# A decoder step on one core: sample-state loads issued by GpSimd, state stores moved behind the last block moves, one weight slab moved behind the key-block stores

## The chip, the core and the metric

The kernel runs on one core of a Trainium2 chip. A core has a matrix engine (TensorE, PE in the rows, with its weight loads as PEld), a vector engine (VectorE, DVE), a scalar engine (ScalarE, ACT), a general engine (GpSimd, POOL) and a sync engine (SyncE, SP) that only issues transfers. Transfers are issued by SP, ACT or POOL and are carried by 16 DMA engines that all issuers share. The metric is the device time of one launch in microseconds (us).

## The reference, cut to what matters

One layer of a hybrid decoder for one prompt of 512 tokens and 8 sample sequences of 4 tokens: an input projection, two token-mixing branches (gated DeltaNet and forgetting attention), a gated merge, an output projection, and a mixture of 64 experts. The change lies in the gated DeltaNet branch:

```python
lmat = beta[..., :, None] * jnp.einsum('nbhik,nbhjk->nbhij', k, k) * dec_strict
sol = lax.linalg.triangular_solve(lmat, rhs, left_side=True, lower=True, unit_diagonal=True)
...
def step(s, xs):
    w1c, w2c, qgc, aqkc, kdc, glc = xs
    u = w1c - jnp.einsum('bhck,bhkv->bhcv', w2c, s)
    o = jnp.einsum('bhck,bhkv->bhcv', qgc, s) + jnp.einsum('bhij,bhjv->bhiv', aqkc, u)
    s = glc[..., None, None] * s + jnp.einsum('bhck,bhcv->bhkv', kdc, u)
    return s, o
```

The prompt goes through this in chunks of 64 tokens. The samples go through the same recurrence token by token, from a given state `state_ssm` (8 sequences x 8 heads x 64 x 64, 1 MB); the states after it are an output, `ssm_sample`.

## The kernel before, in words

The program is a row of blocks, and each block ends when every engine has reached its end. In the block of the change ("the DeltaNet block", lines 1371 to 1781) the 512 prompt tokens are four tiles t = 0 to 3 of 128 tokens (two chunks). Per tile:

- TensorE and VectorE make the decayed key products `LT` (`keys_and_decays`; done at semaphore `lt_done`, L1519/L1520).
- SP stores the 16x16 diagonal blocks of `LT` to memory in eight transfers (`store_key_blocks`, L1689), waits until they have landed, and loads them back in another layout in two (`load_key_blocks`, L1694).
- VectorE inverts the blocks, 31 short instructions (`block_inverses`, L1530 to L1532).
- SP stores the inverses (L1699) and moves them into `Um` in eight transfers (`move_block_inverses`, L1703, semaphore `um_in`).
- TensorE builds the full inverse from them (`levels`, first instruction L1415), then two chunk states (`states`, L1466 to L1474). For t < 3 the keys of tile t+1 are made before the states of tile t, and VectorE inverts the blocks of t+1 between the two states of tile t, so the second state of tile t (its L1472 waits for VectorE's L1552) stands behind that inversion.

TensorE fills its waits with "later pieces": products for the gates and the second modulation, whose weights come in slabs of 2 MB. Slab j is loaded by `send_later(j)` on SP (L227), after the last use of the slab that lay in its half of the buffer. A piece of a gate is L1210, a piece of the modulation is L1205 and L1196. The order of SP's transfers is written out by hand in the block, and so is the place of each piece on TensorE. Ahead of the tiles SP has stored the samples' rows to memory (L1669), and it loads the sample states and these rows back (L1681 to L1683, semaphore `in_load`).

GpSimd scales the gate `z` (L1742) and then runs the four sample tokens on VectorE-like instructions, L1746 to L1770, with the states in `sS`. Then it issues, on its own queue, the state stores (L1774), the stores of the sample outputs (L1775), their return into `qkv_tm` (L1778), and, when the state stores have landed, the load of the branch weights `wbb` (L1781), which takes the place of `sS`. The next block starts on TensorE with products of `wbb` (L438) and on VectorE with the sample outputs.

Of the kernel before, what the change touches and what calls it, by code (L numbers as in the profile page):

```python
# [18 lines left out]
PT = SEQ // P  # L19
# [41 lines left out]
for blk in range(4):  # L61
    heavy, wide, three = iter(range(2)), iter(range(3)), iter(range(3))
    for kind in ("TNXPWTWXPTWN" if blk == 0 else ("XPTWNWTXPTWN", "XPTWTWNXPTW")[blk % 2]):
        n = len(LOADS)
        if kind == "X":
            r = 4 * next(heavy) + blk
# [41 lines left out]
def build(nc, A, O):  # L108
# [38 lines left out]
    c = X0 + 15872  # L147
# [1223 lines left out]
    with nc.Block() as block:  # L1371
# [294 lines left out]
        def _(sp):  # L1666
# [4 lines left out]
            def send_later(j):  # L1671
                before = max(i for i in range(j) if LATER[i][1] == LATER[j][1])
                sp.wait_ge(fill_mm.sem, slab_end[before])
                load_later(sp, j)

            send_later(3)
            st = A["state_ssm"][0].rearrange("b h k v -> (b h) k v")
            sp.wait_ge(rows_out.sem, rows_out.n)
            for half in range(2):
                r = slice(64 * half, 64 * half + 64)  # L1680
                in_load.inc(sp.dma_start(sS[r], st[:, :, 32 * half:32 * half + 32]), 16)  # L1681
                in_load.inc(sp.dma_start(sx[r], scr.rearrange("b h t i d -> (b h) t i d")), 16)
                in_load.inc(sp.dma_start(sab[r], scr_ab.rearrange("b h t c -> (b h) t c")), 16)  # L1683

            def store_key_blocks(t):
                sp.wait_ge(lt_done.sem, t + 1)
                for a in range(NB):
# [30 lines left out]
            send_later(9)  # L1718
            move_block_inverses(2)
            send_later(10)  # L1720
            send_later(11)
            store_key_blocks(3)
            load_key_blocks(3)
            move_block_inverses(3)
            sp.wait_ge(st_sb2.sem, 2 * PT)
            sv4 = A["ssm_prompt"][0, 0].rearrange("(c two) k v -> two k c v", two=2)
# [3 lines left out]
        @block.gpsimd  # L1730
        def _(pool):
            step = chained(pool, gch)
            for g in range(2):
                half = i16[64 * g:64 * g + 64]
                step(pool.memset(half, 0.0))  # L1735
                i16_made.inc(pool.affine_select(out=half, in_=half, compare_op=ALU.not_equal, fill=1.0, base=8 * g,
                                                pattern=[[1, 8], [-1, 16]], channel_multiplier=0))
            pool.wait_ge(i16_made.sem, 2)

            for t in range(NT):  # L1740
                z = z_tm[:, t, :].rearrange("p (h d) -> p h d", h=H)
                step(nc.gpsimd.tensor_tensor(z, z, normg.unsqueeze(1).to_broadcast([P, H, HD]), ALU.mult))  # L1742
            pool.wait_ge(in_load.sem, 96)
            for half in range(2):
                r = slice(64 * half, 64 * half + 64)
                step(nc.gpsimd.tensor_copy(sv[r], sx[r, :, 2, 32 * half:32 * half + 32]))  # L1746
            step(nc.gpsimd.tensor_scalar(snab, sab[:, :, 1], -1.0, None, ALU.mult))
            over_v = lambda x: x.unsqueeze(2).to_broadcast([P, HD, 32])
            by_v = stmp.rearrange("p k v -> p v k")
            TT, TS = nc.gpsimd.tensor_tensor, nc.gpsimd.tensor_scalar  # L1750
            def sum_keys(out):

                n = HD // 2
                while n >= 1:
                    dst = stmp[:, 0:n, :] if n > 1 else out.unsqueeze(1)
                    step(TT(dst, stmp[:, 0:n, :], stmp[:, n:2 * n, :], ALU.add))
                    n //= 2
            for t in range(DS):
                kt, qt = sx[:, t, 1, :], sx[:, t, 0, :]
                step(TT(stmp, sS, over_v(kt), ALU.mult))  # L1760
                sum_keys(skv)
                step(TS(skv, skv, snab[:, t:t + 1], None, ALU.mult))
                step(TT(skv, skv, sv[:, t, :], ALU.add))
                step(TS(skv, skv, sab[:, t, 0:1], None, ALU.mult))
                step(TT(stmp, over_v(kt), skv.unsqueeze(1).to_broadcast([P, HD, 32]), ALU.mult))
                step(TS(sS, sS, sab[:, t, 1:2], None, ALU.mult))
                step(TT(sS, sS, stmp, ALU.add))
                step(TT(stmp, sS, over_v(qt), ALU.mult))
                sum_keys(so[:, t, :])
            step(nc.gpsimd.tensor_copy(skv, so[:, 0, :]))  # L1770
            out = A["ssm_sample"][0].rearrange("b h k v -> (b h) k v")
            for half in range(2):
                r = slice(64 * half, 64 * half + 64)
                state_out.inc(pool.dma_start(out[:, :, 32 * half:32 * half + 32], sS[r]), 16)  # L1774
                so_back.inc(pool.dma_start(scr_o.rearrange("b h t d -> (b h) t d")[:, :, 32 * half:32 * half + 32], so[r]), 16)  # L1775
            pool.wait_ge(so_back.sem, 32)
            for b in range(DB):
                so_back.inc(pool.dma_start(qkv_tm[DS * b:DS * b + DS, PT, 0:W].rearrange("p (h d) -> p h d", h=H),  # L1778
                                           scr_o[b].rearrange("h t d -> t h d")), 16)
            pool.wait_ge(state_out.sem, 32)  # L1780
            branch_in[1].inc(pool.dma_start(wbb, A["w_branch_b"][0].rearrange("(k p) n -> p k n", p=P)), 16)  # L1781

# [1203 lines left out]
```

## Time and profile before

| what | value |
|---|---|
| median of 3 runs | 1532.11 us (1530.42 to 1545.51) |
| the profiled execution | 1546.38 us, its span 1544.6 us |
| TensorE / VectorE / ScalarE / GpSimd busy in the span | 1391.6 / 563.7 / 294.3 / 306.7 us |
| mean granted TensorE clock | 0.948 |
| the DeltaNet block, start to end on TensorE | about 413 to 644 us |

A timeline row gives the start in us from the span's start, the duration, engine, line, operation, what is written<-read, and how often; in brackets the idle time of the engine before it and what ended it. Rows of SP are the time that SP took to issue, not the time of the transfer. "To landing" is the time from the start of an issue until its data are there. A row with "xN" merges N instructions that follow one another.

### The profile page before, as it was taken

The numbers are of one execution on the slowest core, as the hardware profiler recorded it, in microseconds if no ns is written. First come the engines' busy times: TensorE is split into PE (matmuls) and PEld (weight loads), VectorE is DVE, ScalarE is ACT, GpSimd is POOL, SyncE is SP. The second block draws the span as 40 slices with busy tenths as digits, with TensorE's granted clock in tenths as the row PEclk, the third lists the DMA queues.
The fourth block names the chain that finished last, engine by engine and source line by source line (L and its number), as shares of the span: only waits on it lengthen the run. The fifth ranks groups of instructions, "written<-read, shape, count | busy, mean of one in ns | idle before, by whom it ended". The sixth has DMA issues, their size and how long they took to land. (4 is left out here: it accounts for less than half of the span.)

```text
span 1544.6 us, 22271 instructions
## 1 busy us (share of the span) xinstructions
PE 1391.6 (90%) x8654; PEld 796.7 (52%) x8654; DVE 563.7 (36%) x1296; ACT 294.3 (19%) x678; POOL 306.7 (20%) x328
## 2 busy tenths in 40 slices
PE   5999999999959997889978799999899999999966
PEld 3876777664647775776444334443344333433322
DVE  2001465452723464445876334311111111111138
ACT  1002333443313221211112001111111111111121
POOL 5000000000259992000044101211111111111000
PEclk8899999999989998989978899999999999999988
DMA  9411310222463435374001879999999999999575
GB/s 340 160 55 39 108 57 0 74 78 96 148 169 132 138 134 165 133 286 176 34 28 31 338 315 391 410 406 420 422 406 399 408 420 377 416 411 421 208 302 235
DMA packets 114980, 358.53 MB, mean 232 GB/s; under 512 B 37203, under 2 KB 39379, under 8 KB 88755
## 3 DMA queue, kind: packets, MB, share of 16 engines
q1 hardware_dynamic: 89910, 303.43, 51.0%
q0 software_dynamic: 15520, 39.17, 6.5%
q10 hardware_dynamic: 9446, 14.51, 2.7%
q8 instruction: 70, 1.15, 0.3%
q14 instruction: 34, 0.28, 0.0%
HBM read 331.49 MB, written 38.15 MB: 239 GB/s over the span
## 5 line engine op out<-in xcount | busy, mean ns | idle before, releaser
L2127 PE MATMUL bank<-arena 128*32 128x512 f32 (+2 forms) x1536 | 335.5, 616 | 22.5 <-DMA arena<-in_w_up 22.5
L2127 PEld LDWEIGHTS bank<-arena 128*32 128x32 f32 (+2 forms) x1536 | 119.1, 138 | 206.4 <-issue 205.2
L2135 PE MATMUL bank<-arena 128*32 128x512 f32 (+2 forms) x768 | 168.6, 598 | 0.7 <-DVE arena L2882 0.7
L2114 POOL DMA_INDIRECT expert_rows<-arena x46 | 46.5, 1010 | 486.5 <-PE bank L2120 419.7
L2876 DVE TENSOR_TENSOR arena<-arena,bank 128x256 f32<-128x256 f32 x46 | 19.4, 421 | 323.9 <-ACT arena L2530 323.9
L1210 PE MATMUL bank<-arena 128*128 128x272 f32 x512 | 130.1, 407 | 2.9 <-DMA arena<-in_w_in 2.2
L438 PE MATMUL bank<-arena 128*128 128x272 f32 x480 | 114.5, 401 | 4.5 <-DVE arena L1996 2.1
L1210 PEld LDWEIGHTS bank<-arena 128*128 128x128 f32 x512 | 96.7, 195 | 29.8 <-issue 5.9
L2135 PEld LDWEIGHTS bank<-arena 128*32 128x32 f32 (+2 forms) x768 | 55.0, 134 | 110.3 <-issue 109.4
L438 PEld LDWEIGHTS bank<-arena 128*128 128x128 f32 x480 | 93.0, 194 | 25.4 <-DVE arena L1996 3.0
L668 PE MATMUL bank<-arena 128*128 128x272 f32 x384 | 100.5, 406 | 0.0
L455 PE MATMUL bank<-arena 128*128 128x512 f32 (+3 forms) x304 | 89.6, 455 | 0.5 <-DVE arena L2664 0.5
L2530 ACT ACTIVATE arena<-bank 128x256 f32<-128x256 f32 x46 | 17.6, 383 | 347.4 <-PE bank L2127 347.4
L2888 DVE COPY arena<-bank 128x512 f32<-128x512 f32 x46 | 31.8, 691 | 126.9 <-PE bank L2135 126.9
L668 PEld LDWEIGHTS bank<-arena 128*128 128x128 f32 x384 | 70.4, 193 | 14.0 <-issue 1.7
L455 PEld LDWEIGHTS bank<-arena 128*128 128x128 f32 (+1 forms) x304 | 48.5, 200 | 40.3 <-issue 38.9
L2592 POOL DMA_INDIRECT expert_lists<-arena x34 | 32.7, 963 | 150.8 <-DVE arena L2718 141.6
L2536 ACT COPY arena<-bank 128x512 f32<-128x512 f32 x46 | 27.0, 587 | 152.5 <-PE bank L2135 152.5
L2120 PE MATMUL bank<-arena 128*128 128x128 f32 x368 | 49.5, 279 | 7.2 <-DMA arena<-h_rows,arena 7.2
L2110 POOL DMA_INDIRECT arena<-h_rows,arena x46 | 47.1, 1023 | 38.8 <-DVE arena L2054 19.6
L1735 POOL MEMSET arena<- 64x128 f32 x2 | 0.4, 199 | 254.3 <-POOLq L1252 254.3
L2120 PEld LDWEIGHTS bank<-arena 128*128 128x128 f32 x368 | 43.3, 145 | 8.4 <-issue 8.4
(482 smaller groups left out, 1804.2 us busy)
## 6 DMA issues: line engine op xcount, KB each, us to landing
arena<-in_w_gate SPq DMA_DIRECT2D x64, 1024.0 KB
arena<-in_w_up SPq DMA_DIRECT2D x64, 1024.0 KB
arena<-in_w_down SPq DMA_DIRECT2D x64, 1024.0 KB, 15.4
arena<-in_w_ada SPq DMA_DIRECT2D x12, 2048.0 KB, 9.2
arena<-in_w_in SPq DMA_DIRECT2D x11, 2048.0 KB, 9.0
arena<-expert_rows SPq DMA_DIRECT2D x8, 2048.0 KB, 25.5
gate_logits<-arena ACTq DMA_DIRECT2D x16, 272.0 KB, 3.6
arena<-gate_logits SPq DMA_DIRECT2D x8, 544.0 KB, 5.4
```

The lines of the kernel that those rows point to most:

```text
L438: mm = nc.tensor.matmul(pair[i][:, 0:HALF], w[:, k, m * P:(m + 1) * P], rhs[:, k, i * HALF:(i + 1) * HALF], start=k == 0, stop=k == kt - 1)
L455: mm = nc.tensor.matmul(out, lhs[:, k, t * P:t * P + n], w[:, k, cols], start=k == 0, stop=k == kt - 1)
L668: mm = nc.tensor.matmul(out[:, 0:HALF], w[:, k, (m % 4) * P:(m % 4 + 1) * P], hT[:, k, half * HALF:(half + 1) * HALF], start=k == 0, stop= ...
L1210: mm = nc.tensor.matmul(out[:, 0:HALF], w[:, k, m * P:(m + 1) * P], hT[:, k, half * HALF:(half + 1) * HALF], start=k == 0, stop=k == KD - 1)
L2110: return nc.gpsimd.indirect_dma_start(out=into, out_offset=None, in_=h2_d, in_offset=bass.IndirectOffsetOnAxis(ap=rows, axis=0), bounds_ch ...
L2114: return nc.gpsimd.indirect_dma_start(out=y_d, out_offset=bass.IndirectOffsetOnAxis(ap=rows, axis=0), in_=of, in_offset=None, bounds_check ...
L2120: mm = nc.tensor.transpose(bank[half][:, k * P:(k + 1) * P], of[:, kk * P:(kk + 1) * P], ident)
L2127: mm = nc.tensor.matmul(out[rows].rearrange("p (a n) -> p a n", a=2), x[:, k, rows], gate_up_slot(n)[:, :, k, :], start=k == 0, stop=k == ...
L2135: mm = nc.tensor.matmul(out[rows, :], h[:, k, rows], down_slot(n)[:, k, 512 * half:512 * half + 512], start=k == 0, stop=k == 1)
L2536: nc.scalar.copy(Yb[u % RY][:, 0:512], bank[5][:, :]).then_inc(y_a.sem, 1)
L2592: scat.inc(nc.gpsimd.indirect_dma_start(out=list_rows, out_offset=bass.IndirectOffsetOnAxis(ap=adi[:, t, k:k + 1], axis=0), in_=tokval[:, ...
L2888: nc.vector.tensor_copy(Yb[u % RY][:, 512:D], bank[6][:, :]).then_inc(y_v.sem, 1)
```

## The change

Three edits, all in the DeltaNet block.

1. The six loads of the sample states, rows and gates (L1681 to L1683 before) leave SP's queue. GpSimd issues them, ahead of its scaling of `z`, after its own wait for the stored rows.
2. `send_later(11)` moves on SP from ahead of `store_key_blocks(3)` to behind `load_key_blocks(3)`.
3. GpSimd stores and returns the sample outputs first, then waits until the last block moves have landed (`um_in`), then stores the states, then waits for these stores and loads `wbb` as before.

```diff
             send_later(3)
-            st = A["state_ssm"][0].rearrange("b h k v -> (b h) k v")
-            sp.wait_ge(rows_out.sem, rows_out.n)
-            for half in range(2):
-                r = slice(64 * half, 64 * half + 64)
-                in_load.inc(sp.dma_start(sS[r], st[:, :, 32 * half:32 * half + 32]), 16)
-                in_load.inc(sp.dma_start(sx[r], scr.rearrange("b h t i d -> (b h) t i d")), 16)
-                in_load.inc(sp.dma_start(sab[r], scr_ab.rearrange("b h t c -> (b h) t c")), 16)
-
...
             send_later(10)
-            send_later(11)
             store_key_blocks(3)
             load_key_blocks(3)
+            send_later(11)
             move_block_inverses(3)
...
             pool.wait_ge(i16_made.sem, 2)
+
+            st = A["state_ssm"][0].rearrange("b h k v -> (b h) k v")
+            pool.wait_ge(rows_out.sem, rows_out.n)
+            for half in range(2):
+                r = slice(64 * half, 64 * half + 64)
+                in_load.inc(pool.dma_start(sS[r], st[:, :, 32 * half:32 * half + 32]), 16)
+                in_load.inc(pool.dma_start(sx[r], scr.rearrange("b h t i d -> (b h) t i d")), 16)
+                in_load.inc(pool.dma_start(sab[r], scr_ab.rearrange("b h t c -> (b h) t c")), 16)
...
-            for half in range(2):
-                r = slice(64 * half, 64 * half + 64)
-                state_out.inc(pool.dma_start(out[:, :, 32 * half:32 * half + 32], sS[r]), 16)
-                so_back.inc(pool.dma_start(scr_o.rearrange("b h t d -> (b h) t d")[:, :, 32 * half:32 * half + 32], so[r]), 16)
+            halves_of = [(slice(64 * i, 64 * i + 64), slice(32 * i, 32 * i + 32)) for i in range(2)]
+            for r, cols in halves_of:
+                so_back.inc(pool.dma_start(scr_o.rearrange("b h t d -> (b h) t d")[:, :, cols], so[r]), 16)
             pool.wait_ge(so_back.sem, 32)
...
+            pool.wait_ge(um_in.sem, 16 * NB * PT)
+            for r, cols in halves_of:
+                state_out.inc(pool.dma_start(out[:, :, cols], sS[r]), 16)
             pool.wait_ge(state_out.sem, 32)
```

On SP, at the start of the DeltaNet block (tile 0), before; `sample_rows_stored` is the wait for the stored rows, `LT_done` the wait for the key products:

```order
 L1669 DMA sample_rows<-arena 4x8x64 x24
 L227 DMA arena<-in_w_in 128x8x512 [waits later_product]
-L1681 DMA arena<-in_state_ssm 64x64x32 [waits sample_rows_stored]
-L1682 DMA arena<-sample_rows 64x768
-L1683 DMA arena<-sample_gates 64x8
-L1681 DMA arena<-in_state_ssm 64x64x32
-L1682 DMA arena<-sample_rows 64x768
-L1683 DMA arena<-sample_gates 64x8
```

Of these rows the six with a minus are gone from SP: behind the first `in_w_in` slab the wait for the key products of tile 0 is SP's next step.

On SP, at tile 3, before (the first row is slabs 10 and 11):

```order
L227 DMA arena<-in_w_ada 128x8x512 [waits later_product] x2
L1689 DMA key_blocks<-arena 16x8x16 [waits LT_done]
L1689 DMA key_blocks<-arena 16x8x16 x7
L1694 DMA arena<-key_blocks 64x256 [waits key_blocks_stored]
L1694 DMA arena<-key_blocks 64x256
L1699 DMA key_block_inverses<-arena 64x128 [waits block_inverses_done]
```

and now:

```order
L227 DMA arena<-in_w_ada 128x8x512 [waits later_product]
L1681 DMA key_blocks<-arena 16x8x16 [waits LT_done]
L1681 DMA key_blocks<-arena 16x8x16 x7
L1686 DMA arena<-key_blocks 64x256 [waits key_blocks_stored]
L1686 DMA arena<-key_blocks 64x256
L227 DMA arena<-in_w_ada 128x8x512 [waits later_product]
L1691 DMA key_block_inverses<-arena 64x128 [waits block_inverses_done]
```

Slab 11 has gone behind the two loads of key blocks, and so behind the wait for the landed stores.

On GpSimd, at the end of its part of the block:

```order
 L1770 COPY arena<-arena 128x32 [waits pool_step]
-L1774 DMA out_ssm_sample<-arena 4096x1x32 [waits pool_step]
-L1775 DMA sample_out<-arena 256x1x32
-L1774 DMA out_ssm_sample<-arena 4096x1x32
-L1775 DMA sample_out<-arena 256x1x32
-L1778 DMA arena<-sample_out 4x8x64 [waits sample_out_moved]
-L1778 DMA arena<-sample_out 4x8x64 x7
-L1781 DMA arena<-in_w_branch_b 128x4x1024 [waits sample_state_stored]
+L1774 DMA sample_out<-arena 256x1x32 [waits pool_step]
+L1774 DMA sample_out<-arena 256x1x32
+L1777 DMA arena<-sample_out 4x8x64 [waits sample_out_moved]
+L1777 DMA arena<-sample_out 4x8x64 x7
+L1781 DMA out_ssm_sample<-arena 4096x1x32 [waits block_inverses_loaded]
```

The two state stores now stand behind the return of the sample outputs and behind a wait for `um_in`; `in_w_branch_b` still stands behind them and their landing.

## Rows read from the trace of the kernel before

**Rows 1.** Timeline of TensorE, tile 0: start, duration, line, [idle before <-what ended it].

```profile
454.07 3.64 PE L1205 MATMUL bank<-arena 128*32 128x512 f32 x16 [13.14 <-DMA arena<-in_w_ada]
...
468.72 1.15 PE L1415 MATMUL bank<-arena 64*64 64x64 f32 x32
```

**Rows 2.** Timeline of SP's issues, tile 0.

```profile
422.34 0.40 SPq L227 DMA_DIRECT2D arena<-in_w_in  x1
424.10 0.68 SPq L1681 DMA_DIRECT2D arena<-in_state_ssm  x1
424.83 9.01 SPq L1682 DMA_DIRECT2D arena<-sample_rows  x1
...
438.28 3.90 SPq L1689 DMA_DIRECT2D key_blocks<-arena  x8
...
445.70 0.59 SPq L227 DMA_DIRECT2D arena<-in_w_ada  x1
```

**Rows 3.** Timeline of VectorE, first instruction of the inversion of tile 0.

```profile
447.35 0.28 DVE L1530 TENSOR_TENSOR arena<-bank,arena 128x120 f32<-128x120 f32 x1 [19.87 <-DMA arena<-key_blocks]
```

**Rows 4.** Timeline of SP's issues, tile 1.

```profile
481.26 0.39 SPq L227 DMA_DIRECT2D arena<-in_w_in  x1
486.99 4.82 SPq L1689 DMA_DIRECT2D key_blocks<-arena  x8
493.00 1.11 SPq L1694 DMA_DIRECT2D arena<-key_blocks  x2
```

**Rows 5.** Timeline of SP's issues, slabs 10 and 11, and tile 3.

```profile
561.34 19.56 SPq L227 DMA_DIRECT2D arena<-in_w_ada  x2
580.94 10.03 SPq L1689 DMA_DIRECT2D key_blocks<-arena  x8
595.56 1.11 SPq L1694 DMA_DIRECT2D arena<-key_blocks  x2
606.78 1.19 SPq L1699 DMA_DIRECT2D key_block_inverses<-arena  x2
609.29 3.63 SPq L1703 DMA_DIRECT2D arena<-key_block_inverses  x8
```

**Rows 6.** Line view of the slabs (L227), issue to landing.

```profile
DMA to landing us min/median/max: 7.5/8.4/12.8
```

**Rows 7.** Timeline of VectorE, first instruction of the inversion of tile 3.

```profile
598.57 0.28 DVE L1530 TENSOR_TENSOR arena<-bank,arena 128x120 f32<-128x120 f32 x1 [5.49 <-DMA arena<-key_blocks]
```

**Rows 8.** Timeline of TensorE, tile 2's second state, tile 3, next block.

```profile
558.21 3.93 PE L1210 MATMUL bank<-arena 128*128 128x272 f32 x16
...
597.30 1.92 PE L1205 MATMUL bank<-arena 128*32 128x512 f32 x16
607.73 0.37 PE L1472 MATMUL bank<-arena 64*64 64x64 f32 x1 [8.52 <-DVE arena L1552]
...
611.35 6.53 PE L1210 MATMUL bank<-arena 128*128 128x272 f32 x16
617.81 1.15 PE L1415 MATMUL bank<-arena 64*64 64x64 f32 x32
...
644.08 7.57 PE L438 MATMUL bank<-arena 128*128 128x272 f32 x32 [0.50 <-PEq L1371]
```

**Rows 9.** Windows: PE, PEld, DVE, ACT, POOL busy, granted clock, DMA share, GB/s.

```profile
608.00:612.00 4.00, 4.00 (x50) 3.77 (x48) 0.58 (x3) 0.00 (x0) 0.00 (x0) 0.50 0.15 24
```

**Rows 10.** Line view of the block moves (L1703), issue to landing.

```profile
DMA to landing us min/median/max: 1.5/1.7/2.9
```

**Rows 11.** Line view of the state stores (L1774): issue ns, starts; issue to landing.

```profile
L1774 POOL DMA_DIRECT2D out_ssm_sample<-arena x2: 1684/1775/1866, 579.4 to 581.8; - x2
...
DMA to landing us min/median/max: 9.9/11.2/12.4
```

**Rows 12.** Timeline of GpSimd, first instruction of the sample recurrence.

```profile
440.18 0.64 POOL L1746 COPY arena<-arena 64x128 f32<-64x128 f32 x2 [18.00 <-DMA arena<-sample_gates]
```

**Rows 13.** DMA issues, 380 to 640 us: the branch weights, KB, us to landing.

```profile
arena<-in_w_branch_b POOLq DMA_DIRECT2D x1, 2048.0 KB, 8.6
```

## The prediction

> **What bounds the kernel now.** I read the 40 slices of the page first: GpSimd is busy only from about 410 to 620 us, in the DeltaNet block, so the three edits act there, and whatever they win or lose is carried to the end unless the next block waits. Then the timelines of that block, engine by engine, to see which wait ends last. TensorE is busy through most of it and loses time in two places.
>
> Tile 0: TensorE stands idle for 13.14 us, from 440.93 to 454.07, for slab 4 [rows 1]. That slab is issued only at 445.70, since SP must first do the key blocks, and SP comes to these at 438.28: from 424.10 it is issuing the six sample loads, and one of them alone holds it for 9.01 us [rows 2]. VectorE had the key products ready before it began to idle at 447.35 - 19.87 = 427.48 [rows 3]. So SP is 438.28 - 427.48 = 10.8 us late with a chain that everything in this tile follows.
>
> Tile 3: the key-block stores are issued from 580.94 on, directly behind slab 11 (its issue ends at 580.90) and beside the state stores, which GpSimd starts at 579.4 [rows 5, 11]. SP needs 10.03 us for eight issues that took 4.82 in tile 1, and the loads back come 14.6 us after the first store, where tile 1 needed 6.0 [rows 4, 5]. VectorE idles 5.49 us for them [rows 7], TensorE 8.52 us behind VectorE [rows 8], and then its clock is down: the granted share is 0.50, the lower of its two levels, after that idle stretch [rows 9], and a piece of 16 products takes 6.53 us that took 3.93 in tile 2 [rows 8].
>
> **The change, part by part.** *Edit 1 on SP.* Behind slab 3 (issued at 422.34) SP now waits for the key products at 427.48 and stores. From the first store to the issue of the slab behind the loads back took 445.70 - 438.28 = 7.4 us in tile 0 with no slab ahead [rows 2], and to the end of the loads' issue 494.11 - 486.99 = 7.1 us in tile 1 with a slab 5.7 us ahead [rows 4]; now slab 3 is 5.1 us ahead. With the state loads running beside them on GpSimd's queue the upper bound is tile 3's case, 596.67 - 580.94 = 15.7 us [rows 5]. I take 9.4: nearer the first, since slab 3 has 5 us of lead against 0.4 there, and some way towards the second for the state loads. Slab 4 is then issued at 436.9 instead of 445.70, 8.8 us earlier; the bounds give 434.6 to 443.2, 11.1 to 2.5 us earlier. Its transfer keeps the 8.4 us of rows 1 and 2 (454.07 - 445.70), which is also the median of [rows 6]. TensorE then restarts at 445.3, and still idles 4.4 us. VectorE's inversion, the block moves and slab 4 all stand behind the same loads back and move together, and no wait stands ahead of L1415 at 468.72 [rows 1], so the moves stay covered. Term: **-8.8** (-2.5 to -11.1). I count nothing for the clock here.
>
> *Edit 1 on GpSimd.* It now issues six transfers at about 424.1. The nearest price is the state stores of the same shape: 1.7 to 1.9 us of issue each, landing after 9.9 to 12.4 us under load [rows 11]. Two such rounds with four small transfers take about 6 us, so the last one lands by 424.1 + 6 + 12.4 = 442.5 at worst. The scaling of `z`, which ended before 440.18 - 18.00 = 422.18, now runs behind the issues in that wait. The recurrence began at 440.18 [rows 12] and would begin between 437 and 443. It ends with the stores at 579.4 [rows 11]; the first thing needed of it comes after the last block moves, at about 600 in the new time, so some 15 us of cover remain. Cost: 0; without that cover each us late would count in full at the end of the block.
>
> *Edits 2 and 3 in tile 3.* Slab 11 and the state stores are both gone from ahead of the key-block stores, as in tiles 1 and 2. I first keep the old clock of the trace. The loads land in time, so VectorE inverts from 598.57 - 5.49 = 593.08, 5.5 us earlier [rows 7]. The inverses leave SP at 606.78 - 5.5 = 601.3, the moves are issued by 612.92 - 5.5 = 607.4 [rows 5], and the last lands 1.7 us later [rows 10]: 609.1. TensorE leaves its wait at 607.73 - 5.5 = 602.2, idle 3.0 us instead of 8.52. If its clock stays up, the state and the two pieces take 10.08 - (6.53 - 3.93) = 7.5 us or less, to 609.7 with the state itself still at the old pace, and L1415 starts when the moves land, 609.1, since the state too is faster at full clock. It started at 617.81 [rows 8]. Term: **-8.7**. If the clock falls anyway it is -5.5; no row supports more than -9.
>
> *Slab 11, moved later.* It now follows the loads back: 580.9 + 7.1 = 588.0, landing at 596.4; the piece that needs it starts at 597.30 [rows 8], so it is not waited for. At the slowest landing of [rows 6], 12.8 us, the piece ends at 602.7, 0.5 us past TensorE's restart. Cost: 0 (up to 0.5).
>
> *The added wait of GpSimd.* Behind the wait for the moves (609.1, old clock) stand the two state stores and the branch weights, and for these TensorE waits at the start of the next block. That start comes 644.08 - 617.81 = 26.3 us after L1415, so at 635.4. The stores land by 609.1 + 1.9 + 12.4 = 623.4 at the worst row [rows 11], and the weights 8.6 us later [rows 13]: 632.0. Cover: 3.4 us, cost 0. This is the thinnest cover of the change.
>
> Sum: -8.8 - 8.7 = -17.5 us, so 1546.4 - 17.5 = 1528.9 for the profiled execution. The median of the runs shown is 14.3 us below it and nothing in the trace tells where that lies, so I carry the difference over: 1532.1 - 17.5 = 1514.6, **1515 us**.
>
> **The rivals.** *A, collision at tile 0.* The state loads delay the stores as in tile 3. For: one shared set of 16 engines, and 14.6 us there. Against: slab 3 has 5 us of lead, and the state stores took 10 us to land, so most of the loads come when the stores are through. Total -2.5 - 8.7 = -11.2: 1520.9.
>
> *B, the queue was not the wait.* The loads on another queue move the same bytes over the same engines, the block stores wait as long, and tile 0 gains nothing: 1532.1 - 8.7 = 1523.4. Against it stands the 9.01 us in which SP could issue nothing else [rows 2]. The Trainium skill, "DMA: Bandwidth & Descriptors", section "Issuing engines are not separate DMA queues", says that issuing from several engines saves only the sequencer's issue time, usually small beside the transfer. The trace agrees on the shared engines and differs on small: here the issue is longer than a slab's 8.4 us.
>
> *C, the clock falls in tile 3 after 3 us of idling.* -8.8 - 5.5 = -14.3: 1517.8. Against: TensorE's shorter waits around tile 2 leave a piece at 3.93 us [rows 8].
>
> *D, slower: GpSimd's queue gives its data late.* Place: the state stores behind the new wait, with `wbb` behind them. Each us past the 3.4 us of cover delays the next block by one, and the kernel is slower than before once the stores land 17.5 + 3.4 = 20.9 us later than assumed, 35 us after the moves; at 45 us it would be +10, 1542. For: GpSimd's stores took 9.9 to 12.4 us. Against: that was beside a slab, and nothing of that size runs beside them now. The Trainium skill, "SBUF — State Buffer", section "SBUF: two separate sides", warns that VectorE can lock GpSimd out of the port through which it writes its descriptors, and so starve transfers issued there. No row here shows a transfer stopped in that way.
>
> **How the numbers follow.** Forecast 0.55, A 0.20, B 0.08, C 0.12, D 0.05. About 1% (15.3 us, 1516.8) is what a measurement of this kernel can tell from no change: its three runs lie 15 us apart. The forecast's own range, by its bounds, is 1512 to 1521 (terms -11.1 - 8.7 and -2.5 - 8.7); with some us for the spread of runs its lower end becomes 1506. Faster by over 1% needs most of both terms: nearly all of the forecast, little of the others, 0.50. Within 1%: A, B, C and the rest of the forecast, 0.45. Slower by over 1%: D, 0.05. The range 1506 to 1528 takes in A, B and C with 5 us of spread above B, and leaves out D and the tails.
>
> **What would show it.** Right: the first key-block store of tile 0 issued near 427.5 and slab 4 near 437; TensorE's wait for that slab 4 to 5 us; in tile 3 the stores issued in under 5 us, no VectorE wait for key blocks, a TensorE wait of about 3 us at L1472 with the granted clock at its upper level behind it; 7 us from that L1472 to the L1415 of tile 3 (617.81 - 607.73 = 10.1 before); no wait for `wbb` at L438. Wrong: slab 4 after 441 (A) or 445 (B); the clock at half behind the wait at tile 3 (C); a wait at L438 (D). A recurrence that begins much after 443 would spoil the cover on GpSimd, and a gain that is seen at L438 but not at the end would mean that a later block waits for something else.

## The result, and the profile after

The changed kernel takes 1530.35 us (median; 1519.27 to 1538.11) where the kernel before takes 1538.61 us (median; 1528.49 to 1545.51): a ratio of **0.9939 [0.9919, 0.9959]**, which of 1538.6 us is 9.4 us less (6.3 to 12.5). The ratio is not the quotient of the two medians; these lie 8.3 us apart, a quotient of 0.9946, inside the interval. The forecast was 1515 us with a gain of 17.5 us, and its range ended at 1528, so the measured time lies 2.4 us outside it. The sign and the two places were right; both terms were too large, and the base of 1532.1 us, a median of three runs, lay 6.5 us below the median of twenty.

The profiled execution of the changed kernel took 1530.71 us, its span is 1528.9 us and its mean granted clock 0.956 (0.948 before).

**Tile 0.** SP's issues after the change (start, duration, line, what is written<-read), to be held against [rows 2]:

```profile
417.73 0.40 SPq L227 DMA_DIRECT2D arena<-in_w_in  x1
422.74 4.33 SPq L1681 DMA_DIRECT2D key_blocks<-arena  x8
436.33 1.17 SPq L1686 DMA_DIRECT2D arena<-key_blocks  x2
437.54 0.59 SPq L227 DMA_DIRECT2D arena<-in_w_ada  x1
```

The queue is free, as forecast: the stores follow 5.0 us behind slab 3, and the 9.01 us issue is gone. But from the first of the eight 8 KB stores until SP can load them back 436.33 - 422.74 = 13.6 us pass, and slab 4 is issued 14.8 us after that first store. I had taken 9.4. The transfers of that stretch, 415 to 440 us, show why (KB each, median us from issue to landing):

```profile
arena<-in_w_in SPq DMA_DIRECT2D x1, 2048.0 KB, 14.6
...
arena<-in_state_ssm POOLq DMA_DIRECT2D x2, 512.0 KB, 9.1
...
key_blocks<-arena SPq DMA_DIRECT2D x8, 8.0 KB, 8.9
```

In tiles 1 to 3 of this execution the key-block stores land after 1.6 to 2.1 us (the median of each tile's eight); here, behind slab 3 on their queue and beside the state loads of GpSimd's, they take 8.9, and slab 3 itself takes 14.6 us against the 8.4 of [rows 6] (10.9 for this slab in the kernel before). GpSimd began the state loads 2.7 us behind slab 3:

```profile
420.42 1.86 POOL L1736 DMA_DIRECT2D arena<-in_state_ssm  x1 [9.65 <-DMA sample_rows<-arena]
```

TensorE in that stretch, against [rows 1]:

```profile
432.51 9.92 PE L1210 MATMUL bank<-arena 128*128 128x272 f32 x32 [5.92 <-DMA arena<-in_w_in]
445.54 1.93 PE L1205 MATMUL bank<-arena 128*32 128x512 f32 x16 [3.10 <-DMA arena<-in_w_ada]
...
457.50 1.15 PE L1415 MATMUL bank<-arena 64*64 64x64 f32 x32
```

The wait for slab 4 fell from 13.14 to 3.10 us, but 5.92 us of waiting for slab 3 came in ahead of it (2.22 before). How the two share it changes from execution to execution. Of the six below that have edit 1 and the state loads at this place, three look like this one; in the other three slab 3 lands sooner, TensorE waits 0 to 3.5 us for it, and then 8.4 to 10.9 us for slab 4. The two waits together are 9.0 to 12.6 us in all six, against 13.7 to 15.4 in the five with the loads on SP.

**Tile 3.** SP and TensorE, against [rows 5, 8]:

```profile
569.44 3.62 SPq L1681 DMA_DIRECT2D key_blocks<-arena  x8
574.25 1.11 SPq L1686 DMA_DIRECT2D arena<-key_blocks  x2
575.40 0.59 SPq L227 DMA_DIRECT2D arena<-in_w_ada  x1
589.92 1.10 SPq L1691 DMA_DIRECT2D key_block_inverses<-arena  x2
592.35 3.62 SPq L1695 DMA_DIRECT2D arena<-key_block_inverses  x8
```

```profile
581.42 3.94 PE L1210 MATMUL bank<-arena 128*128 128x272 f32 x16
...
590.87 0.36 PE L1472 MATMUL bank<-arena 64*64 64x64 f32 x1 [3.05 <-DVE arena L1552]
...
594.49 5.50 PE L1210 MATMUL bank<-arena 128*128 128x272 f32 x16
599.92 1.15 PE L1415 MATMUL bank<-arena 64*64 64x64 f32 x32
```

From the first store to the loads back SP needs 4.8 us where it needed 14.6, and TensorE's wait at L1472 is 3.05 us, almost to the digit the forecast's 3.0. Yet the piece of 16 products behind it takes 5.50 us, not 3.94 as a like piece does ahead of it. The windows (PE, PEld, DVE, ACT, POOL busy, granted clock, DMA share, GB/s) say why:

```profile
587.00:591.00 4.00, 0.95 (x11) 0.13 (x6) 3.48 (x16) 0.58 (x1) 0.00 (x0) 0.98 0.02 4
591.00:595.00 4.00, 4.00 (x49) 3.87 (x50) 0.61 (x2) 0.00 (x0) 0.00 (x0) 0.50 0.16 25
595.00:599.00 4.00, 4.00 (x13) 3.06 (x12) 3.00 (x6) 0.00 (x0) 1.44 (x1) 0.66 0.09 8
```

After 3 us of idling the granted clock stood at 0.50, the lower of its two levels, as it had after 8.5 us [rows 9]. GpSimd's queue at the end of the block:

```profile
597.56 3.26 POOL L1781 DMA_DIRECT2D out_ssm_sample<-arena  x2 [12.52 <-DMA arena<-key_block_inverses]
609.15 0.81 POOL L1783 DMA_DIRECT2D arena<-in_w_branch_b  x1 [8.34 <-DMA out_ssm_sample<-arena]
```

The weights landed 8.2 us after 609.15, and the next block began at 626.18 with no wait for them: the cover that I had called the thinnest held with 9 us to spare.

### The profile page after: what moved, and what is told of

Its sections match the earlier page's. It is cut to its first block and busy times, and to the rows that moved or that the text cites. A ratio compares the mean times of both kernels' runs of the same rounds, so it can differ in the third digit from the quotient of the medians.

```text
span 1528.9 us, 22272 instructions
## 1 busy us (share of the span) xinstructions
PE 1387.6 (91%) x8654; PEld 798.4 (52%) x8654; DVE 562.9 (37%) x1296; ACT 294.4 (19%) x678; POOL 311.2 (20%) x334
## 5 line engine op out<-in xcount | busy, mean ns | idle before, releaser
L1210 PE MATMUL bank<-arena 128*128 128x272 f32 x512 | 130.5, 408 | 6.6 <-DMA arena<-in_w_in 5.9
L438 PE MATMUL bank<-arena 128*128 128x272 f32 x480 | 114.1, 400 | 6.1 <-DVE arena L1998 3.7
L1210 PEld LDWEIGHTS bank<-arena 128*128 128x128 f32 x512 | 97.1, 195 | 32.7 <-issue 11.4
L438 PEld LDWEIGHTS bank<-arena 128*128 128x128 f32 x480 | 92.9, 194 | 26.7 <-DVE arena L1998 4.6
L2122 PE MATMUL bank<-arena 128*128 128x128 f32 x368 | 49.5, 279 | 7.4 <-DMA arena<-h_rows,arena 7.4
```

Of the source, the lines that this page charges most:

```text
L438: mm = nc.tensor.matmul(pair[i][:, 0:HALF], w[:, k, m * P:(m + 1) * P], rhs[:, k, i * HALF:(i + 1) * HALF], start=k == 0, stop=k == kt - 1)
L1210: mm = nc.tensor.matmul(out[:, 0:HALF], w[:, k, m * P:(m + 1) * P], hT[:, k, half * HALF:(half + 1) * HALF], start=k == 0, stop=k == KD - 1)
L2122: mm = nc.tensor.transpose(bank[half][:, k * P:(k + 1) * P], of[:, kk * P:(kk + 1) * P], ident)
```

## The experiments

Three lengths (us) are followed through the profiled executions, one execution each: the **lead of tile 0** (from SP's first store of sample rows, the same instruction in every kernel, to L1415 of tile 0), **tile 3's turn** (from L1415 of tile 2 to that of tile 3) and the **whole block** (from that first store to the next block's first product, L438). Times are medians; ratios are against the kernel before in the same session. "Idle products" are products whose result nothing reads, put where TensorE would wait.

| kernel | us | ratio [95%] | lead of tile 0 | tile 3's turn | whole block |
|---|---|---|---|---|---|
| before | 1538.61 | | 54.8 | 55.2 | 230.1 |
| before, once more | 1540.57 | 1.0009 [0.9990, 1.0028] | 54.1 | 54.6 | 230.3 |
| edit 1 alone | 1539.64 | 1.0002 [0.9975, 1.0029] | 50.1 | 53.5 | 223.5 |
| edit 2 alone | 1541.84 | 1.0011 [0.9983, 1.0039] | 52.2 | 51.4 | 222.0 |
| edit 3 alone | 1534.52 | 0.9971 [0.9944, 0.9999] | 52.2 | 50.3 | 221.0 |
| edits 1, 2 | 1539.47 | 1.0002 [0.9972, 1.0033] | 51.5 | 52.8 | 222.3 |
| edits 1, 3 | 1533.91 | 0.9956 [0.9927, 0.9984] | 48.6 | 49.5 | 216.4 |
| edits 2, 3 | 1533.19 | 0.9960 [0.9936, 0.9985] | 53.8 | 49.5 | 223.6 |
| all three (the change) | 1530.35 | 0.9939 [0.9919, 0.9959] | 48.1 | 48.7 | 216.8 |
| edits 1, 2, weights held back | 1531.79 | 0.9951 [0.9926, 0.9975] | 49.1 | 47.8 | 215.7 |
| change + early state loads | 1524.21 | 0.9891 [0.9855, 0.9926] | 45.3 | 49.6 | 213.5 |
| change + idle products, tile 2 | 1527.27 | 0.9906 [0.9871, 0.9940] | 50.0 | 46.2 | 214.6 |
| both additions | 1524.15 | 0.9891 [0.9868, 0.9913] | 44.8 | 46.2 | 209.7 |
| both, + idle products, tile 0 | 1523.37 | 0.9898 [0.9871, 0.9924] | 43.6 | 47.3 | 209.9 |

**Each edit by itself.** Theory: the terms add up. Rival: one edit's gain depends on another.

```diff
-                in_load.inc(sp.dma_start(sS[r], st[:, :, 32 * half:32 * half + 32]), 16)
...
+                in_load.inc(pool.dma_start(sS[r], st[:, :, 32 * half:32 * half + 32]), 16)
```

> Edit 1 alone: GpSimd issues the six sample loads, slab 11 and the state stores stay as they were before. Theory (parts add): tile 0 saves what it saved in the changed kernel's trace, 6.7 us at the L1415 of tile 0 (4.0 from slab 4, 2.7 from a clock that stays up behind it); tile 3 now meets its key stores 7 us sooner while GpSimd ends its recurrence at the old time, so the state stores come some 6 us after the key stores and no longer collide with them, and only slab 11 stays ahead of them: tile 3 saves 3 to 6 us although nothing was edited there. Time 9 to 12 us under the kernel before. Rival (tile 3 needs its own edits): VectorE still waits some 5 us for the key blocks of tile 3, time 5 to 7 us under the kernel before. Rival (the loads only changed queue): no gain, within 3 us.

```diff
-            send_later(11)
             store_key_blocks(3)
             load_key_blocks(3)
+            send_later(11)
```

> Edit 2 alone: slab 11 is issued behind the loads back of the key blocks of tile 3; the loads stay on SP and the state stores where they were. Theory (slab 11 is what stood ahead): the key stores of tile 3 are issued in under 5 us and land before the state stores' first packets, VectorE waits for nothing at its inversion, the L1415 of tile 3 comes 6 to 6.5 us sooner after that of tile 2 than before; time 4 to 7 us under. Rival (the state stores are what stood ahead): the key stores still take 10 us or more to land, under 2 us of gain. Slab 11 itself now runs beside the state stores and may land late: if its piece is waited for, the gain is smaller by that wait.

```diff
-                state_out.inc(pool.dma_start(out[:, :, 32 * half:32 * half + 32], sS[r]), 16)
...
+            pool.wait_ge(um_in.sem, 16 * NB * PT)
+            for r, cols in halves_of:
+                state_out.inc(pool.dma_start(out[:, :, cols], sS[r]), 16)
```

> Edit 3 alone: the state stores wait for the last block moves; the loads stay on SP, slab 11 stays ahead of the key stores of tile 3. Theory (slab 11 is what stood ahead): the key stores still run behind slab 11, which now has the DMA engines to itself and lands some 8 us after its issue instead of 12.8; the loads back come at about 591 us on the old clock instead of 595.6, and VectorE's wait shrinks from 5.5 to about 1; time 3 to 6 us under. Rival (the state stores are what stood ahead): the wait is gone and the gain is the whole 6.5. Rival (the added wait costs): TensorE waits for the branch weights at the start of the next block, and the kernel is no faster or slower.

Edits 1 and 2 alone gain nothing, edit 3 alone 4.5 us (0.2 to 8.6). Edit 1 did shorten tile 0 in its trace, but VectorE still waited 4.46 us for tile 3's key blocks (5.49 before). With edit 2 tile 3's key-block stores did land 4.8 us after the first of them, as in the change, but the loads back, beside the state stores, then took up to 7.1 us (up to 2.2 in the change), and TensorE waited 5.04 us for slab 11. So tile 3 took back a part. It did not take back all: the traces of edit 1 alone and of edit 2 alone are still 7 to 8 us ahead when the next block starts (223.5 and 222.0 us against 230.1 and 230.3), as is that of both together (222.3), and the times show nothing of it. One trace each does not tell where that goes.

**Edits 1 and 2 together** (the change with the state stores at their old place).

```diff
+            for half in range(2):
+                r = slice(64 * half, 64 * half + 64)
+                state_out.inc(pool.dma_start(out[:, :, 32 * half:32 * half + 32], sS[r]), 16)
...
-            pool.wait_ge(um_in.sem, 16 * NB * PT)
-            for r, cols in halves_of:
-                state_out.inc(pool.dma_start(out[:, :, cols], sS[r]), 16)
```

> Edits 1 and 2 without edit 3: the state stores stay directly behind the recurrence. Theory (edit 3 is idle once edit 1 has moved tile 3 ahead of the recurrence's end): the state stores start some 5 us after the key stores of tile 3 and run beside slab 11 alone; the time is that of the changed kernel within 2 us, 8 to 12 us under the kernel before. Rival (edit 3 is needed): slab 11 beside the state stores lands so late that its piece is waited for behind VectorE's inversion, or the block moves are slowed; 3 us or more slower than the changed kernel.

Nothing, 1.0002. Its trace shows two waits that the changed kernel's does not have. TensorE:

```profile
596.64 3.64 PE L1205 MATMUL bank<-arena 128*32 128x512 f32 x16 [5.79 <-DMA arena<-in_w_ada]
602.65 3.93 PE L1210 MATMUL bank<-arena 128*128 128x272 f32 x16
608.83 1.15 PE L1415 MATMUL bank<-arena 64*64 64x64 f32 x32 [2.25 <-DMA arena<-key_block_inverses]
```

and the transfers between 590 and 612 us (KB each, median us to landing):

```profile
arena<-in_w_branch_b POOLq DMA_DIRECT2D x1, 2048.0 KB, 10.3
...
arena<-key_block_inverses SPq DMA_DIRECT2D x8, 8.0 KB, 4.7
key_block_inverses<-arena SPq DMA_DIRECT2D x2, 32.0 KB, 2.8
```

Slab 11, put behind the loads back, now ran beside the state stores, and TensorE waited 5.8 us for it (where the changed kernel waits 3.05 us for VectorE). And the 2 MB of branch weights, issued at 597.27, ran beside the inverse stores and the moves of tile 3: these land after 4.7 us and not 1.7 [rows 10]. In the kernel before, the same weights, issued at 600.17 and landed 8.6 us later [rows 13], were nearly through when the inverse stores went out at 606.78 [rows 5]; once tile 3 comes earlier, they meet. With edit 1 alone the inverse stores took 4.8 us (2.1 before), with edit 2 alone the moves 5.5; in every kernel with edit 3 the moves took 1.7 to 1.8. What TensorE lost by it at L1415 is less than the gain that is missing: 2.25 us with both edits, and with edit 1 and with edit 2 alone

```profile
611.13 1.15 PE L1415 MATMUL bank<-arena 64*64 64x64 f32 x32 [0.33 <-DMA arena<-key_block_inverses]
```

```profile
608.80 1.15 PE L1415 MATMUL bank<-arena 64*64 64x64 f32 x32 [1.56 <-DMA arena<-key_block_inverses]
```

**The weights held back, the state stores not.** Edits 1 and 2 with one wait more; this is to tell the weights from the state stores.

```diff
             pool.wait_ge(state_out.sem, 32)
+            pool.wait_ge(um_in.sem, 16 * NB * PT)
             branch_in[1].inc(pool.dma_start(wbb, A["w_branch_b"][0].rearrange("(k p) n -> p k n", p=P)), 16)
```

> Edits 1 and 2, the state stores left early, and of edit 3 only its effect on the 2 MB branch weights: GpSimd waits for the block moves ahead of that one load. Edits 1 and 2 without edit 3 gave 1.000, all three 0.994. Theory W (the branch weights, which came early and ran beside tile 3's inverse stores and moves, gave the gain back): the moves land 7.7 us behind the 16 products of L1210 in place of 10 to 12, L1415 of tile 3 comes 2 to 4 us sooner than with edits 1 and 2 (196.2 there), and the ratio is 0.996 to 0.998. Theory S (the state stores, which ran beside the loads back and slab 11, gave it back): no change from edits 1 and 2, ratio 1.000, slab 11 still late by 5 us or more.

0.9951 against 1.0002: one wait ahead of one load is worth 7.8 us (some 2 to 14 by the two intervals), of the 9.7 that edit 3 is worth on top of edits 1 and 2. GpSimd's issue, and TensorE behind it:

```profile
602.49 0.81 POOL L1782 DMA_DIRECT2D arena<-in_w_branch_b  x1 [4.33 <-DMA arena<-key_block_inverses]
```

```profile
592.39 3.21 PE L1205 MATMUL bank<-arena 128*32 128x512 f32 x16 [3.18 <-DMA arena<-in_w_ada]
...
601.96 1.15 PE L1415 MATMUL bank<-arena 64*64 64x64 f32 x32 [0.48 <-DMA arena<-key_block_inverses]
```

The moves landed in 1.7 us again, as theory W says, and TensorE still waited 3.2 us for slab 11. But the two traces differ in one thing more, which this edit does not set. With edits 1 and 2 alone GpSimd's state stores went out ahead of SP's loads back, which then landed after 5.2 and 8.6 us:

```profile
576.93 1.68 POOL L1774 DMA_DIRECT2D out_ssm_sample<-arena  x1 [0.31 <-POOL arena L1770]
```

```profile
579.13 2.15 SPq L1686 DMA_DIRECT2D arena<-key_blocks  x2
```

With the weights held back they went out behind them, and the loads back landed after 2.1 and 2.2 us:

```profile
578.81 1.68 POOL L1774 DMA_DIRECT2D out_ssm_sample<-arena  x1 [0.31 <-POOL arena L1770]
```

```profile
577.51 1.11 SPq L1686 DMA_DIRECT2D arena<-key_blocks  x2
```

Of the 5.0 us by which tile 3's turn is shorter (52.8 to 47.8), 1.8 is the wait for the moves (2.25 to 0.48); 3.5 come ahead of L1210's piece, where TensorE waited for slab 11 before the branch weights were issued (597.27), so they are theory S's part. That holding back the weights pays is shown by the times, of 10 and 12 runs; how the loss in the times divides between W and S stays open.

**Edits 2 and 3; edits 1 and 3.** The change with the loads back on SP:

```diff
+                in_load.inc(sp.dma_start(sS[r], st[:, :, 32 * half:32 * half + 32]), 16)
...
-                in_load.inc(pool.dma_start(sS[r], st[:, :, 32 * half:32 * half + 32]), 16)
```

> Edits 2 and 3 without edit 1: the tile-3 half of the change alone. Two theories of what the change is worth. (a) Terms add up: tile 3 gives its own -6.5 us here and tile 0 its -3 later, so about 1538.4 - 6.5 = 1532 (ratio 0.996), with the loads back of tile 3's key blocks landed within 5 us of the first store, no VectorE wait for them, and L1415 of tile 0 at its old place, 52 us behind the first store of the sample rows. (b) The edits need one another, since each alone left something that shut the gain out again: then tile 3 here is no better than with edit 3 alone (ratio 0.997), and the rest appears only with edit 1 as well.

and the change with slab 11 ahead again:

```diff
+            send_later(11)
             store_key_blocks(3)
             load_key_blocks(3)
-            send_later(11)
```

> Edits 1 and 3, slab 11 left ahead of the key-block stores. Theory: with the state stores gone, slab 11 alone holds up the loads back of tile 3 by about 5 us (as with edit 3 alone: 9.7 us from first store to landing against 4.8), VectorE waits about 1.5 us for them; tile 0 as in the changed kernel. So the time is some 4 us above the changed kernel, about 1534 (0.997). Rival: slab 11's place is worth nothing once the state stores are gone, and the time is that of the changed kernel, 0.994.

0.9960 and 0.9956. With edit 3 in place the other two pay about what theory (a) says: edit 1 some 3 us (0.9939 against 0.9960), edit 2 some 2 to 3 (0.9939 against 0.9956). Both differences lie inside the intervals, and these hold theory (b)'s 0.997 as well; tile 3's turn of 49.5 us, against 50.3 with edit 3 alone, does not part the two either.

**State loads out of the way in tile 0.**

```diff
             st = A["state_ssm"][0].rearrange("b h k v -> (b h) k v")
+            for half in range(2):
+                r = slice(64 * half, 64 * half + 64)
+                in_load.inc(pool.dma_start(sS[r], st[:, :, 32 * half:32 * half + 32]), 16)
             pool.wait_ge(rows_out.sem, rows_out.n)
             for half in range(2):
                 r = slice(64 * half, 64 * half + 64)
-                in_load.inc(pool.dma_start(sS[r], st[:, :, 32 * half:32 * half + 32]), 16)
```

> The changed kernel, with GpSimd issuing the two state loads at once, ahead of its wait for the sample rows; the four small loads stay behind the wait. Theory (collision in tile 0): the two 512 KB loads ran beside slab 3 and the key-block stores, made TensorE wait 5.9 us for slab 3 and the loads back land some 4 us late. Taken out of their way, the slab-3 wait goes below 2 us, the first store to the issue of the loads back takes under 11 us (13.6 in the changed kernel), L1415 of tile 0 comes 3 to 6 us sooner (42 to 45 us behind the first store of the sample rows; 48.1 in the changed kernel), and the time is 1525 to 1527 (0.991 to 0.993). Rival: the stores are slow because of their own many small pieces on SP's queue, with slab 3 ahead of them; then L1415 stays at 47 to 49 and the time at 0.994. Second rival: the state loads now collide with slab 2 and the sample rows, and the gain of tile 0 goes to a wait before it.

0.9891, below the range I gave. GpSimd's two state loads, SP and TensorE:

```profile
414.45 3.51 POOL L1735 DMA_DIRECT2D arena<-in_state_ssm  x2 [0.32 <-POOL arena L1728]
```

```profile
426.11 3.65 SPq L1681 DMA_DIRECT2D key_blocks<-arena  x8
435.11 1.17 SPq L1686 DMA_DIRECT2D arena<-key_blocks  x2
436.32 0.59 SPq L227 DMA_DIRECT2D arena<-in_w_ada  x1
```

```profile
432.80 9.26 PE L1210 MATMUL bank<-arena 128*128 128x272 f32 x32 [2.85 <-DMA arena<-in_w_in]
444.67 3.30 PE L1205 MATMUL bank<-arena 128*32 128x512 f32 x16 [2.61 <-DMA arena<-in_w_ada]
```

From the first store to the loads back 9.0 us (13.6 in the change), to slab 4 10.2 (14.8); the wait for slab 3 is 2.85 us, not under 2 but half; L1415 comes after 45.3 us, just outside the 42 to 45. So the state loads caused 4.6 of the 13.6 us. The 9.0 that are left, against 5.1 to 6.3 in the executions with the loads on SP, stand behind slab 3 on SP's own queue; the first rival may hold for that rest, and no run tests it. In this pair of traces the lead gains 2.8 us where the times say 7.4; over the two executions with early loads and tile 0 otherwise the same (45.3 and 44.8) against the six with late ones (mean 49.6) it gains 4.5. The state loads need nothing that this block makes, so they had no reason to wait for the sample rows.

**The clock in tile 3.**

```diff
                 later_pieces(pe, (t, "state", ch), 1)
+                if t == PT - 2 and ch == 1:
+                    for _ in range(13):
+                        nc.tensor.matmul(bank[4][k, 384:512], ident[:, k], ident, start=True, stop=True)
                 pe.wait_ge(un_sb.sem, 2 * n + 2)
```

> The changed kernel, with 13 extra products of 64x128 into an unused part of a bank, placed on TensorE ahead of its wait for VectorE in tile 2 of the last block of states, where it idled for 3.05 us. Their result is not used. Theory (the idle stretch alone brings the clock down behind it): the 16 products of L1210 there return from 5.50 to about 3.9 us, L1415 of tile 3 starts when the block moves have landed, 2.5 us sooner, and the time falls by 2 to 3 us to about 0.992. Rival (the clock falls for something else, as an average over all the work): the 16 products stay at 5.5 us and the time stays at 0.994.

```profile
593.16 3.05 PE L1471 MATMUL bank<-arena 128*64 128x128 f32 x26
```

```profile
598.15 3.93 PE L1210 MATMUL bank<-arena 128*128 128x272 f32 x16
602.38 1.15 PE L1415 MATMUL bank<-arena 64*64 64x64 f32 x32 [0.29 <-DMA arena<-key_block_inverses]
```

With the wait filled (the L1471 row, where each of the 13 has two records), the 16 products take 3.93 us and L1415 starts when the moves land: tile 3's turn is 46.2 us against 48.7. It is not one trace alone: in all three kernels with this filling the piece takes 3.93 us, and in the five that have edit 3 and no filling, with waits of 2.45 to 4.58 us at L1472, it takes 5.0 to 6.1. So filling the idle stretch is enough to keep the clock up there. The time, 0.9906 [0.9871, 0.9940], agrees with 2.5 us and does not prove them.

**Both, and more of it in tile 0.**

> Both additions to the changed kernel: state loads issued ahead of the wait, and 13 idle products to keep TensorE's clock up in tile 2. Alone they gave 0.9891 and 0.9906 against before, the changed kernel 0.9939. If the two act in different places (tile 0 and tile 3), they add: 0.9939 - 0.0048 - 0.0033 = 0.986, some 1517 us. Rival: the clock is granted as a budget, so that what is held up in tile 3 is taken away later; then it is no faster than with the early loads alone, 0.989.

```diff
         b = LATER[slab][1]
+        if slab in (3, 4) and slab not in warmed:
+            warmed.add(slab)
+            for _ in range(10):
+                nc.tensor.matmul(out[0:64, 0:128], ident[:, 0:64], ident, start=True, stop=True)
         pe.wait_ge(later_in[b].sem, 16 * sum(LATER[j][1] == b for j in range(slab + 1)))
```

> The same as early_warm, with 10 idle products more ahead of each of TensorE's waits for slab 3 and slab 4 in tile 0 (2.9 and 2.6 us of idling, after both of which the clock was at its lower level for 3.4 us). Theory: the clock stays up there, the 16 products behind slab 4 take 1.9 us in place of 3.3, and L1415 of tile 0 comes 1.4 to 2 us sooner than with early alone (45.3): 0.985, some 1515 us. Rival: the wait for slab 4 takes up what the clock gives, or L1415 is bound by the block moves (41.8), and the time stays at that of early_warm.

0.9891 and 0.9898: no faster than the early loads alone, so both expectations were missed and the times are those of the rivals. In the traces the idle products do what they should (tile 3's turn 46.2 and 47.3, with the second filling the lead of tile 0 1.6 us shorter than with early loads alone), and the whole block is 3.6 to 3.8 us shorter, but no time came of it. The first rival's reason does not show: from 640 to 1080 us the granted clock is 0.93 with early loads alone, and 0.94 and 0.95 with the fillings, and from 1080 to 1515 us it is 0.96 in all three, so no clock was taken back in these traces. Whether the spread of the runs hides the gain stays open. The three kernels with early loads agree on 0.989 to 0.990 and beat the kernel before; against the changed kernel only the interval of both additions lies clear, and just so.

**The kernel before, once more.**

> The kernel before once more, as a second profiled execution of it. The five single and paired edits that keep SP's sample loads or not showed L1415 of tile 0 at about 52 to 54 us behind the first store of the sample rows where the profiled execution of before showed 54.8, with a wait of 2.2 us for slab 3 that others did not have. Theory: the profiled execution of before was an unlucky one, and this one shows L1415 of tile 0 at 52 to 54, and of tile 3 at 201 to 203 (203.9 there), with the same pattern in tile 3 (first key-block store to landing 12 to 15 us, VectorE waiting 4 to 6 us, TensorE 7 to 9 us). Ratio 1.000 within 0.003. Rival: 54.8 and 203.9 are its usual times, and the profiles of the experiments differ for a reason of their own.

Theory missed: its tile 3 is as long as in the first profile, its lead of tile 0 only 0.7 us shorter. So the profile that I forecast from was a fair one in these two places. One execution is still one execution: over the five executions with the old tile 0 the lead runs from 52.2 to 54.8, mean 53.4.

## Why the prediction was too large

**The base.** I carried the profile's sum over to the median of three runs, 1532.1; twenty runs gave 1538.6. That is 6.5 of the 15.7 us by which the forecast missed; the other 9.2 are the gain, 17.5 forecast against 8.3 between the medians. The statement "nothing in the trace tells where that lies" was right; three runs did not tell either. The trace's own base would have erred about as far to the other side, 1546.4 against 1538.6.

**Tile 0, -8.8: mis-sized, rival A happened.** The step that failed is "I take 9.4" for first store to slab 4: it was 14.8. The upper bound that I had put there, 15.7 from tile 3 [rows 5], was the nearer row. I argued that the stores would be through before most of the state loads come; but these run from 420.42 on, beside slab 3, and SP's stores stand behind slab 3 on SP's own queue. The six executions with edit 1 and late state loads have a mean lead of 49.6 us, against 53.4: **-3.9**, near the lower bound of -2.5. What I did not count: in the changed kernel's profile the clock was up behind slab 4 (1.93 us for 16 products, 3.64 in [rows 1]).

**Rival B, half right.** The Trainium skill, "DMA: Bandwidth & Descriptors", section "Issuing engines are not separate DMA queues", says that a second issuing engine saves the issue time and no more. The 9.01 us of issue were saved, and some 4.5 us were lost again to slower transfers, which the experiments with early loads returned.

**Tile 3, -8.7: mechanism right, the clock wrong.** VectorE's wait is gone, TensorE's is 3.05 us, SP's steps run as forecast. The step that failed is "if its clock stays up": it fell after 3 us (rival C). The experiment that fills the wait shows it. Tile 3's turn is 54.4 us on average without edits 2 and 3 (55.2, 54.6, 53.5) and 49.3 with them (48.7, 49.5, 49.6): **-5.1**, beside the -5.5 that I had given for a fallen clock. The row that I held against C, a piece at 3.93 us between shorter waits [rows 8], could not settle it.

**The sum of what was measured** is -3.9 - 5.1 = -9.0 us; the runs say 9.4 (6.3 to 12.5). That they meet so closely is partly luck: by the whole block alone the change's one trace is 13.4 us ahead (216.8 against 230.1 and 230.3), and the rest of that execution, 902.7 us, is 2 to 6 us longer than in the two of the kernel before (900.5 and 896.3). A and C together would have been -2.5 - 5.5 = -8.0. I gave each a chance of its own and none to both, though nothing excludes one by the other.

**Costs at nothing.** Slab 11 was not waited for, GpSimd's new wait cost nothing, the next block did not wait: right. But I had read edit 3 only as the state stores leaving the key blocks' way, and the branch weights only as what might come late. Their coming *early* mattered: with edits 1 and 2 in place and edit 3 not, holding them back is worth 7.8 us (some 2 to 14). That it is also what makes edit 1 or edit 2 by itself worth nothing is not shown; TensorE waits only 0.33 and 1.56 us for the moves there. In the sum this did no harm, since the change has all three.

## What to carry to other kernels

When work moves earlier, look at what it will now run beside, not only at what it no longer waits for: a 2 MB load that had been harmless came to run beside the last block moves, and holding it back brought most of the gain of two edits. A transfer that needs nothing from the block can go ahead of the block's first wait, and moving it to another queue frees the issuing engine but not the transfers beside it. Take the base from many runs, and where two rivals can both be true, give the pair a chance and its own sum.

## What the runs showed of the hardware

- Eight stores of 8 KB land after 1.6 to 2.1 us in tiles 1 to 3 of the changed kernel, and in its tile 0 after 8.9 us behind a 2 MB slab of their own queue with two 512 KB loads on another; moves of 8 KB take 1.7 us, and 4.7 to 5.5 beside a 2 MB load on another queue.
- The length of a wait alone does not tell whether the clock falls. In the changed kernel it stood at 0.50 behind the 3.05 us of tile 3 (with early loads behind 2.45 us there), but at 1.00 behind the 3.10 us for slab 4, and at 0.51 behind 1.95 us ahead of L1415 in tile 1. The windows of the last two (columns as above):

```profile
446.00:450.00 4.00, 4.00 (x27) 2.47 (x20) 2.59 (x9) 0.59 (x1) 3.73 (x4) 1.00 0.09 20
...
506.00:509.00 3.00, 3.00 (x64) 3.00 (x62) 0.00 (x0) 1.49 (x4) 3.00 (x1) 0.51 1.02 378
```

  and TensorE at the latter:

```profile
505.17 1.71 PE L1415 MATMUL bank<-arena 64*64 64x64 f32 x32 [1.95 <-DMA arena<-key_block_inverses]
```

- Identical code ahead of any edit differs by up to 2.6 us between single executions (the lead of tile 0, 52.2 to 54.8), so a term of 2 us is not to be read from one pair of profiles.
